# When GpSimd may issue its first gather of expert rows, in a decoder block on eight cores

### What is the reference?

```python
# h: 16 meta tokens and 256 positions, D = 2048
hn = rms_norm(h, mix_norm_g); proj = hn @ w_in            # 2048 x 3072
xp, xa, xg = split(proj, 1024)
ya = pool_mix(xp) @ pool_w * pool_scale                   # windows 2, 4, 8, 16
yb = silu(layer_norm(conv31(xa * sigmoid(xg)))) @ conv_pw_w + conv_pw_b
h = h + concat(ya, yb) @ w_out
xn = rms_norm(h, ffn_norm_g)
q = (xn @ peer_wq).reshape(B, T, 8, 2, 128)               # 8 heads, two halves
s = einsum("bthpd,hpnd->bthpn", q, keys)
sv, si = top_k(s, 16)                                     # per half
top_score, pos = top_k(all 256 sums of one from each half, 16)
ids, gate = expert_of(si, pos), softmax(top_score)        # 128 ids per position
act = gate * gelu(einsum(xn, down[ids]))                  # gathered rows of 2048
h = h + einsum(act, up[ids])
out = rms_norm(h, final_norm_g)[16:]
```

### Which lines change?

Before GpSimd issues the gather of down tile 0, it also waits until weight chunk 57 of 0 to 59, the third from the end, has landed. Nothing else is changed; all later gathers are issued in order behind the first.

```diff
@@ constants @@
 WHOLE = 27
+HELD_BACK = 2
 QUARTERED = 1
@@ block.gpsimd @@
         for n, (is_up, i) in enumerate(GATHERS):
             load, quartered = CHUNKS + n, i - (TILES - QUARTERED)
             if not is_up and i % TOPK == 0:
                 pool.wait_ge(index_ready, i // TOPK + 1)
+            if n == 0:
+                wait_loaded(pool, CHUNKS - HELD_BACK - 1)
             if is_up and i % BATCH == 0:
                 pool.wait_ge(index_up_ready, i // BATCH + 1)
```

### What did one profiled run look like?

How to read it: one execution, slowest core, us unless ns; L and a number is a source line. 1 busy time by engine, 2 the same in 40 slices (tenths; PEclk the granted TensorE clock), 3 DMA queues, 4 the chain that set the end, 5 groups by cost and what they waited for, 6 DMA issues and landing times.

```text
span 394.6 us, 5503 instructions; the slowest of 8 cores (393.5 to 394.6 us)
## 1 busy us (share of the span) xinstructions
PE 296.9 (75%) x1832; PEld 109.7 (28%) x1834; DVE 145.3 (37%) x270; ACT 119.4 (30%) x242; POOL 103.9 (26%) x101
## 2 busy tenths in 40 slices
PE   0699675888579677577547357889998999999674
PEld 0233222336123111033005121223233543452132
DVE  0600814500100020306125779999997500011001
ACT  2021101010500021111001165998878365420001
POOL 1000000024000000000575228880646553325300
PEclk9999998899755586856555556999899979998999
DMA  7999999999999999999999999999999999999993
GB/s 196 323 357 342 339 334 342 349 350 319 332 340 325 349 355 342 341 341 331 320 341 345 338 329 345 342 336 337 327 337 331 328 344 339 339 322 345 336 327 120
DMA packets 18927, 129.60 MB, mean 328 GB/s; under 512 B 2600, under 2 KB 2984, under 8 KB 3368
## 3 DMA queue, kind: packets, MB, share of 16 engines
q1 hardware_dynamic: 9074, 65.22, 48.9%
q0 software_dynamic: 9392, 63.26, 47.3%
q10 hardware_dynamic: 434, 0.76, 0.6%
HBM read 132.83 MB, written 0.26 MB: 337 GB/s over the span
## 4 chain that ended last, share of the span: by engine, by line
DMA 33%; PE 23%; SPq 23%; DVE 8%; issue 7%; ACT 4%; POOL 1%; POOLq 0%; DVEq 0%; ACTq 0%
DMA ring<-in_weights 27%; SPq L338 21%; PE ps L814 7%; DMA ring<-in_up,index 6%; PE ps L879 5%; DVE ring L1140 5%; PE ps L796 4%; ACT same L550 3%; SPq L342 2%; PE ps L593 1%; PE ps L858 1%; PE ps L825 1%; PE ps L667 1%; PE ps L799 1%; PE ps L849 1%
## 5 line engine op out<-in xcount | busy, mean ns | idle before, releaser
L550 ACT ACTIVATE same<-ps,small 128x1024 f32<-128x1024 f32 (+7 forms) x80 | 76.5, 961 | 33.7 <-PE ps L796 24.6
L418 POOL DMA_INDIRECT ring<-in_down,index x32 | 49.7, 1554 | 120.4 <-PE ps L593 94.2
L1140 DVE SCALAR_TENSOR_TENSOR ring<-ring,xrep 128x2048 f32<-128x2048 f32 x32 | 71.9, 2287 | 14.9 <-DMA ring<-in_down,index 14.9
L593 PE MATMUL ps<-ring,hg 128*64 128x512 f32 x192 | 50.1, 653 | 26.7 <-DVE fold_rep L956 13.8
L814 PE MATMUL ps<-same,spread 128*32 128x512 f32 (+3 forms) x288 | 54.4, 607 | 3.9 <-DVE spread L1149 3.5
L414 POOL DMA_INDIRECT ring<-in_up,index_up x31 | 41.4, 1335 | 54.5 <-DVE index_up L1184 24.3
L593 PE MATMUL ps<-ring,xg 128*32 128x512 f32 x128 | 28.1, 951 | 22.0 <-DMA ring<-in_weights 22.0
L796 PE MATMUL ps<-code 32*128 32x512 bf16 (+3 forms) x144 | 33.8, 400 | 8.6 <-ACT same L550 8.1
L879 PE MATMUL ps<-ring,spread 128*32 128x512 f32 x216 | 33.8, 638 | 3.2 <-DMA ring<-in_up,index_up 3.2
L593 PE MATMUL ps<-ring,mix 128*32 128x512 f32 x128 | 23.8, 830 | 8.5 <-DMA ring<-in_weights 8.5
L593 PEld LDWEIGHTS ps<-ring,hg 128*64 128x64 f32 x192 | 14.5, 148 | 55.6 <-issue 55.5
(11 more groups left out here) (198 smaller groups left out, 288.2 us busy)
## 6 DMA issues: line engine op xcount, KB each, us to landing
ring<-in_weights SPq DMA_DIRECT2D x60, 1024.0 KB, 33.4
pool_w<-in_pool_w SPq DMA_DIRECT2D x1, 1024.0 KB, 36.6
keys<-in_keys SPq DMA_DIRECT2D x1, 1024.0 KB, 33.4
hT<-in_hT ACTq DMA_DIRECT2D x1, 512.0 KB, 4.3
ring<-in_down,index POOLq DMA_INDIRECT x32, 30.3
ring<-in_up,index_up POOLq DMA_INDIRECT x31, 21.4
out<-out_sb SPq DMA_DIRECT2D x1, 192.0 KB, 2.1
vec<-in_vec ACTq DMA_DIRECT2D x1, 160.0 KB, 9.8
```

Of the source, the lines that this page charges most:

```text
L418: nc.gpsimd.indirect_dma_start(rows[:, :], None, down_d, bass.IndirectOffsetOnAxis(ap=index[:, i:i + 1], axis=0)).then_inc(s_rows[load % R ...
L550: nc.scalar.activation(same[n % len(same)][:, lo - h * SPLIT:hi - h * SPLIT], seen.rearrange("p a c -> p (a c)")[:, lo - h * SPLIT:hi - h ...
L593: m = matmul(ps[part:part + width, bank, :], stationary[:, k0 + k, :], ring[c % RING][:, k * COLS:(k + 1) * COLS], start=(r == 0 and k * w ...
L1140: v_.scalar_tensor_tensor(out=rows, in0=rows, scalar=1.0, in1=xrep[:], op0=ALU.mult, op1=ALU.mult, accum_out=hidden[:, i:i + 1]).then_inc( ...
```

### How long did it take before?

| | |
|---|---|
| median of 3 runs | 397.0 us (396.56 to 397.32) |
| profiled execution, time | 396.2 us |
| profiled execution, span of the slowest core | 394.6 us |
| spans of the eight cores | 393.5 to 394.6 us |
| mean granted TensorE clock of the cores | 0.810 to 0.847 |
| busy: TensorE, VectorE, ScalarE, GpSimd | 75%, 37%, 30%, 26% of the span |
| moved by DMA | 129.60 MB, mean 328 GB/s |
| weights queue (q1), gathers queue (q0) | 65.22 MB and 63.26 MB |
| DMA share in the 40 slices of the span | 7 tenths in the first, 3 in the last, 9 or more in all between |

### Did it help?

New time over old: 1.0036, so close to no change.

| | before | with the change |
|---|---|---|
| median | 397.19 us (396.56 to 398.03, 11 runs) | 398.44 us (397.88 to 399.83, 11 runs) |
| ratio to before | 1 | 1.0036, 95% interval 1.0027 to 1.0045 |
| profiled execution, time | 396.2 us | 397.99 us |
| its spans, mean of eight cores | 394.1 us | 395.1 us |
| its slowest core | 394.6 us (core 6) | 396.4 us (core 7) |

The change makes the kernel slower by 0.36%, 1.25 us in the medians.

A forecast was written before the change was run, and what follows sets the result against it. DMA was taken to bound the kernel where the change acts; minus 3.5 us in the index chain, of which 0.4 us was counted at the end, gave 396.6 us, with 395.1 to 398.0 in 8 of 10 cases.

The forecast's parts named there:

- The issue of the first gather: GpSimd's gather of down tile 0: issued at about 194.3 us instead of 190.18, 4.1 us later.
- The last two weight chunks: Chunks 58 and 59 at the end of the weights: almost undisturbed by gathers, landing near 197.4 and 200.5 us.
- The second dot product: Dot product 1, before ranking: same total of bytes needed, so still starting near 206.9 us and ending near 209.2.
- the ranking of head group 1: After dot product 1: ranking starts near 209.5 us instead of 213.06.
- this earlier chain: Ranking, indices, duplicates and up indices: minus 3.5 us, of which at most about 1 us comes back at the end.
- the DMA engines are full before and after: DMA to the last gather: same bytes, share 0.99 and 340 GB/s, so an earlier issue only lengthens the backlog.
- the hole: DMA near 200 us: gathers' data starts after weights run out, about 1 us idle, 398.0 us; slower given chance 0.22.
- the 5 us assumed: First gather's start: its rows began to slow the weights some 5 us after issue, estimated from chunk 58's lost 1.7 us.
- The credit of 0.4 us: End of the kernel: 0.4 us counted as gained from small gaps in DMA, out of at most about 1 us.

### Why was the prediction wrong?

**The main cause.** The kernel is bound by its DMA engines almost from start to end, and the wait makes them move less for about 15 us: 305, 302 and 316 GB/s in the three stretches of 5 us from 195 us, where they moved 338 to 342 before. On average a core moves 0.40 MB less between 190 and 220 us than before (9.73 instead of 10.13 MB); that is 1.2 us at 336 GB/s, and the spans grow by 1.0 us on average (1.25 us in the medians, ratio 1.0036, interval 1.0027 to 1.0045). Two more kernels moved the wait, on another chip, where the kernel before took 401.61 us. With the shorter wait, for the fourth weight chunk from the end instead of the third, the rate stayed at 336 to 339 GB/s from 195 to 210 us and the time was that of the kernel before (ratio 0.9997, 0.9983 to 1.0011). With the wait lengthened to the last weight chunk, a core moved 2.31 MB less than with that shorter wait, and the mean span was 6.9 us longer, which is 2.31 MB divided by 333 GB/s.

**What the prediction had right.** The issue of the first gather was put at 194.3 us; it is at 194.0 to 195.8 us on the eight cores. The last two weight chunks were put at 197.4 and 200.5 us; they are multiplied from 196.7 to 198.4 and from 199.2 to 201.1. The second dot product was put at 206.9 us and the ranking of head group 1 (the top-16 search on VectorE that yields the second half of the indices) at 209.5; on the slowest core they start at 207.44 and 209.66. It also said that this earlier chain brings next to nothing, and it brings nothing that can be seen: from 220 to 380 us both kernels move 335.9 GB/s, and a run with the wait kept and the ranking put back was slower than the kernel before by much the same 0.3% (1.0031, 1.0016 to 1.0046) as the change. Within that interval neither gain nor loss hangs on the ranking.

**The step that failed: "the DMA engines are full before and after".** The prediction let the weights fill the engines until the last chunk lands near 200.5 us and the gathers' rows follow about 5 us after the issue, at 199 to 200 us: two ends that just meet. It named the hole as the strongest way to the other side, at 1 us and 398.0 us, but gave "slower" a chance of only 0.22. Three things in that sum came out otherwise.

- *The weights run out earlier than the last landing says.* These lines are the weights' queue of the slowest core in the microseconds from 195, 196 and 197 us (packets, MB, share of the 16 engines):

```profile
q1 hardware_dynamic: 39, 0.30, 106.5%
q1 hardware_dynamic: 28, 0.17, 54.8%
q1 hardware_dynamic: 24, 0.14, 34.9%
```

  The next three are 17%, 12% and 2%, and only then is the last chunk in. The Trainium skill (DMA: Bandwidth & Descriptors, "Why a DMA increments its semaphore by 16 and not by 1") says that the 16 engines finish independently and that only the full 16 means that all has landed; the long tail of the weights agrees with it.
- *The gathers' rows start sooner after the issue than the 5 us assumed, but thinly.* The 5 us held in the kernel before: issued at 190.18 us, first packets between 195 and 196. With the change they are issued at 195.78 us on the slowest core and show 8 packets in the microsecond from 198, 23 in the next and 48 in the one after. That is 2 to 3 us after the issue, and still too late and too few for weights that thin out from 196 us: from 196 to 200 us this core moved 178 GB/s; the slowest core of before moved 332.
- *The first gathers run slowly even where the engines count as busy.* This is the larger part. On the mean of the cores the share of 195 to 200 us is 0.94 instead of 1.00, which is 0.3 us of idle time (1.5 us on the slowest core, where the share is 0.70); the rest of the 1.2 us lies in packets that take longer. These lines are the gathers' queue in 204 to 208 us, first before (core 6), then with the change (core 7):

```profile
q0 software_dynamic: 184, 1.32, 97.8%
```

```profile
q0 software_dynamic: 158, 1.16, 96.2%
```

The share is alike, but 158 packets pass instead of 184: 0.390 us for each (0.962 x 16 engines x 4 us / 158) against 0.340. Before, the gathers' packets were slow at their start too (84 in 196 to 200 us at a share of 59.5%, 0.453 us each), but 85 weight packets of 0.312 us lay beside them, and the mean of the cores stayed at 338 to 342 GB/s.

**The credit of 0.4 us** for small gaps in DMA later on was not seen either: the rate after 220 us is the same 335.9 GB/s. The term that was mis-sized is therefore the effect of the change on DMA: counted as minus 0.4 us, measured as plus 1.2. The range ended at 398.0 us, the price of a hole of 1 us with no slow start behind it.

**The cores agree.** From 195 to 210 us core 4 moved 323 GB/s and core 7 moved 274, the most and the least of the eight; before, the cores moved 334 to 344.

```profile
core 4: 393.2 us, clock 0.812
...
core 7: 396.4 us, clock 0.825
```

The core with the least loss has a shorter span than it had before (393.7 us), and the core with the most loss is the slowest. The time is that of the slowest core.

### What carries over to other kernels?

In a kernel whose DMA engines are full throughout, as here, giving one stream priority over another is worth nothing unless what it speeds up sets the end. Wherever the queues together cannot keep up the rate, the bytes missed have to be moved later, and their time was added at the end in these runs. When one stream takes over from another, let them overlap for longer than the start of the second takes: count back from where the first stream's packets begin to thin out, not from the landing of its last transfer, and read the rate in GB/s as well as the busy share.

### What did the runs show of the hardware that I had not expected?

- *A stream of gathers starts slowly.* With the gathers issued only after the last weight chunk, nothing else was in the queues, and the mean of the cores was 268, 272 and 301 GB/s in the three stretches from 205 to 220 us, then 333. The share was 0.94, 0.95 and 0.99. The dot products of VectorE do not explain it, as the first of them started at 209.3 to 211.2 us. Why the first gathers' packets take longer is open; no run here isolates it.
- *First row and first tile.* In that run the first gather starts on GpSimd at 203.10 us (core 6); the queue shows one packet in 204 to 205 us and 26 in the next. The Trainium skill (DMA: Bandwidth & Descriptors, Specifications) gives about 1 us to the first byte on this path; one to two microseconds agree with it roughly. The delay was longer with weights still queued: 2 to 3 us with the change (issued at 195.78 us) and 5 us before (issued at 190.18 us). What sets it is open. The whole tile of 1 MB is ready for VectorE at 210.18 us, 7.1 us after the start, with an empty machine before it and further gathers behind it.
- *A little gather traffic stretches a weight chunk.* With the wait before the second gather instead of the first, a single 1 MB tile was issued ahead of the wait, and the second-to-last weight chunk took 4.4 us (core 2) instead of about 3.1. The last one took 6.3 us, by which time rows of later gathers flowed too. The Trainium skill (DMA: Bandwidth & Descriptors, "Queues, rings and completion order") says that each DMA engine takes turns, packet by packet, between the queues that have work; the 85 weight packets beside 84 gather packets in 196 to 200 us before agree.
